# One loop of expert pairs for experts 2 to 29 in a streaming mixture-of-experts block

**Profile.** How to read it: one execution, slowest core, us unless ns; L and a number is a source line. 1 busy time by engine, 2 the same in 40 slices (tenths; PEclk the granted TensorE clock), 3 DMA queues, 4 the chain that set the end, 5 groups by cost and what they waited for, 6 DMA issues and landing times.

```text
span 1026.2 us, 11169 instructions
## 1 busy us (share of the span) xinstructions
PE 978.7 (95%) x4610; PEld 418.4 (41%) x4610; DVE 215.3 (21%) x472; ACT 104.8 (10%) x181; POOL 8.5 (1%) x27
## 2 busy tenths in 40 slices
PE   9999999999999999899999999999999989898996
PEld 7685534343434333333434343433334333332432
DVE  2234423121121211121212112121112121120121
ACT  2251200000000000000000000000000000000102
POOL 0010000000000000000000000000000000000000
PEclk9999999999999999999999999999999999999999
DMA  9967799999999999999999999999999999999995
GB/s 337 420 274 291 266 383 427 429 428 429 428 429 429 429 429 427 428 427 426 429 429 429 429 429 429 427 429 429 428 428 429 428 427 429 429 429 427 427 426 215
DMA packets 35392, 418.51 MB, mean 408 GB/s; under 512 B 4364, under 2 KB 5032, under 8 KB 10152
## 3 DMA queue, kind: packets, MB, share of 16 engines
q1 hardware_dynamic: 33584, 417.09, 96.7%
q10 hardware_dynamic: 1784, 1.08, 0.4%
HBM read 417.10 MB, written 1.05 MB: 407 GB/s over the span
## 4 chain that ended last, share of the span: by engine, by line
PE 69%; DMA 25%; DVE 3%; issue 2%; ACT 1%; SPq 0%; DVEq 0%; ACTq 0%
PE bank L1349 56%; DMA ring<-in_w_gate_up_dram 13%; PE acc L1349 12%; DMA ring<-in_w_down_dram 12%; DVE area L1160 1%; DVE area L1157 1%; PE bank L1751 1%; DVE area L1096 1%; DMA ring<-in_w_in_dram 1%; ACT wpool L745 1%; DVE sel L858 0%; DVE area L1164 0%; ACT late L819 0%; PE bank L1582 0%; DVE masks L1073 0%
## 5 line engine op out<-in xcount | busy, mean ns | idle before, releaser
L1349 PE MATMUL bank<-ring,area 128*64 128x512 f32 (+1 forms) x1832 | 411.5, 594 | 13.4 <-DMA ring<-in_w_gate_up_dram 13.4
L1349 PEld LDWEIGHTS bank<-ring,area 128*64 128x64 f32 (+1 forms) x1832 | 132.1, 138 | 283.9 <-issue 254.1
L1349 PE MATMUL bank<-ring,wpool 128*64 128x512 f32 x864 | 192.3, 596 | 11.4 <-DMA ring<-in_w_down_dram 6.6
L1154 DVE TENSOR_SCALAR area<-bank 128x512 f32<-128x512 f32 x31 | 21.4, 692 | 444.2 <-PE bank L1349 444.2
L1349 PEld LDWEIGHTS bank<-ring,wpool 128*64 128x64 f32 x864 | 59.8, 137 | 123.9 <-issue 107.9
L741 ACT ACTIVATE bank<-area 128x512 f32<-128x512 f32 x32 | 19.2, 602 | 495.2 <-DVE area L1154 495.2
L1349 PE MATMUL bank<-masks,xres 128*128 128x128 f32 x492 | 66.0, 287 | 2.1 <-DVE masks L1073 0.3
L1349 PEld LDWEIGHTS bank<-masks,xres 128*128 128x128 f32 x492 | 60.4, 196 | 17.7 <-issue 16.6
L1178 DVE COPY wide<-bank 64x512 f32<-64x512 f32 x30 | 20.8, 694 | 198.9 <-PE bank L1349 192.6
L1349 PE MATMUL acc<-wide,masks 128*128 128x512 f32 x120 | 55.5, 606 | 0.0
L1349 PE MATMUL bank<-area 128*64 128x512 f32 (+2 forms) x228 | 47.0, 559 | 0.6 <-DVE area L931 0.5
(11 more groups left out here) (195 smaller groups left out, 429.1 us busy)
## 6 DMA issues: line engine op xcount, KB each, us to landing
ring<-in_w_gate_up_dram SPq DMA_DIRECT2D x113, 2048.0 KB, 24.5
ring<-in_w_down_dram SPq DMA_DIRECT2D x54, 2048.0 KB, 25.6
area<-in_w_gate_up_dram SPq DMA_DIRECT2D x13, 2048.0 KB, 18.9
late<-in_w_down_dram SPq DMA_DIRECT2D x5, 2048.0 KB, 17.2
ring<-in_w_down_dram SPq DMA_DIRECT2D x6, 1024.0 KB, 41.9
ring<-in_w_in_dram SPq DMA_DIRECT2D x8, 512.0 KB, 9.9
ring<-in_w_in_dram SPq DMA_DIRECT2D x4, 1024.0 KB, 17.1
ring<-in_w_out_dram SPq DMA_DIRECT2D x4, 1024.0 KB, 15.7
```

The costliest lines, as they stand in the source:

```text
L1154: v.tensor_scalar(gatec, gbank[:], LIMIT, None, ALU.min).then_inc(gc, 1)
L1349: return t.matmul(o, l, r, start=start, stop=stop, skip_group_check=True)
```

**Starting point.**

| what | value |
|---|---|
| device time, median of 3 (range) | 1027.93 us (1027.42 to 1028.03) |
| span of the profiled execution | 1026.2 us |
| device time of the profiled execution itself | not recorded beside its span |
| PE / DVE / ACT busy | 978.7 / 215.3 / 104.8 us |
| HBM read | 417.10 MB |
| mean granted TensorE clock | 0.998 |
| PE waits for gate and up weights | 13.4 us in 14 waits |
| PE waits for down weights | 6.6 us in 5 waits |

**Task.**

```python
def reference(x, ...):                       # x: (1, 256, 1024), one layer
    h = rms_norm(x, norm1_g)
    proj = h @ w_in                          # 1024 x 2048: q, k, v (8 heads of 64), u (512)
    sb = rms_norm(stick_breaking_attention(q, k, v), sb_norm_g)
    pool = multiscale_pool(u, w_pool, pool_scale)
    x = x + concat(sb, pool) @ w_out
    x = x + moe_ffn(rms_norm(x, norm2_g))
    return rms_norm(x, final_norm_g)

def moe_ffn(h):                              # 32 experts, 256 tokens, 4 experts for each token
    gates = softmax(top_4(h @ w_router + b_router))
    ...                                      # each expert sees the tokens that chose it
def expert_ffn(xb, e):                       # gate_up: 1024 x 2048, down: 1024 x 1024
    gu = xb @ w_gate_up[e] + b_gate_up[e]
    gate, up = min(gu[:, :F], 7), clip(gu[:, F:], -7, 7)
    return ((up + 1) * gate * sigmoid(1.702 * gate)) @ w_down[e] + b_down[e]
```

**Modification.** The pair loop over 22 places now covers experts 2 to 29, 14 iterations in place of 5. The four-expert loop over 16 places and the written-out experts 28 and 29 are gone; experts 30 and 31 stay written out. The loads of the last pair take the places that the pair of experts 28 and 29 gives free, in the order of that pair's use, ten of them before its end and two in halves while expert 30 runs. The matrices that the last pair needs (`pick_one`, `scat_one`, `info_of_each`, `final_gain`) are made in the last pair itself. The diff, cut to its core:

```diff
-    BODY = 4
-
-
-    PAIRS = 5
-    FIRST = 2 + 2 * PAIRS
-    NLOOP = (NE - FIRST) // BODY
-    PER_PAIR, PER_BODY = 2 * PER_EXPERT, BODY * PER_EXPERT
+    PER_PAIR = 2 * PER_EXPERT
+    PAIRS = NE // 2 - 2
+    LAST_E = NE - 2
     EXTRA = 6
     PLACES = RING + EXTRA
...
-    ROUND = [PAIR_PLACES[p] for p in (0, 1, 2, 3, 4, 8, 9, LAST)]
-    assert len(FIRST_PLACES) == PER_PAIR and sorted(ROUND) == list(range(0, RING, 2))
-    assert PER_BODY % RING == 0 and UP_CHUNKS == 8 and DOWN_CHUNKS == 4 and (NE - FIRST) % BODY == 0
-
-
-    def slot_of(n, stage="ring"):
+    assert len(FIRST_PLACES) == PER_PAIR and UP_CHUNKS == 8 and DOWN_CHUNKS == 4
+
+
+    def slot_of(n, stage):
 
         if stage == "first":
             return FIRST_PLACES[n]
-        if stage == "pair":
-            return PAIR_PLACES[n // 2] + n % 2
-        return ROUND[n // 2 % len(ROUND)] + n % 2
+        return PAIR_PLACES[n // 2] + n % 2
...
-    LAST_LOADS = [(0, c, 24 + c) for c in range(0, 8, 2)]
-    LAST_LOADS += [(1, c, 32 + c if c < 4 else None) for c in range(0, 8, 2)]
-    LAST_LOADS += [(r, 8 + c, 36 + 4 * r + c) for r in range(2) for c in (0, 2)]
-    LAST_SINGLE = 40
+        return (first_signals(pair) + pair_signals(pair, n // 2 + 1)
+                + (PAIR_PLACES[SINGLE_LOAD] // 2 == pair))
+
+
+
+    LAST_LOADS = [(r, c) for r in range(2) for c in range(0, 8, 2)]
+    LAST_LOADS += [(r, UP_CHUNKS + c) for r in range(2) for c in (0, 2)]
+    LAST_PLACES = [PAIR_PLACES[p] for p in (0, 1, 2, 3, 4, 6, 7, 8, 9, LAST, 0, 1)]
+    LAST_SINGLE = 10
...
-            def ring_loads():
-
-                e = FIRST - 2
-                for j, place_of in enumerate(ROUND):
-                    p = LAST if j == len(ROUND) - 1 else PAIR_PLACES.index(place_of)
-                    if p > SHARED and j == SHARED:
-                        sp.wait_ge(chunks_used, e * PER_EXPERT + 2 * SHARED + 2)
+            def last_loads():
+
+                e = LAST_E - 2
+                m = 0
+                for p in range(LAST + 1):
+                    if p == SHARED:
+                        sp.wait_ge(chunks_used, e * PER_EXPERT + 2 * p + 2)
                         load_pair(e, LAST)
-                    sp.wait_ge(chunks_used, e * PER_EXPERT + 2 * p + 2)
-                    load_two(FIRST + j // 6, j % 6 * 2, place_of)
-
-            def load_expert(e, m0, begun=0):
-
-                for c in range(begun, PER_EXPERT, 2):
-
-                    sp.wait_ge(chunks_used, e * PER_EXPERT + (c + 1) - (RING - 1))
-                    load_two(e, c, slot_of(m0 + c))
+                    elif PAIR_PLACES[p] != RING + 4:
+                        sp.wait_ge(chunks_used, e * PER_EXPERT + 2 * p + 2)
+                        r, c = LAST_LOADS[m]
+                        load_two(LAST_E + r, c, LAST_PLACES[m])
+                        m += 1
+                for m in range(LAST_SINGLE, len(LAST_LOADS)):
+                    r, c = LAST_LOADS[m]
+                    for n in range(2):
+                        sp.wait_ge(chunks_used, LAST_E * PER_EXPERT + 2 * (m - LAST_SINGLE) + n + 1)
+                        load_one(LAST_E + r, c + n, LAST_PLACES[m] + n, last_in[m - LAST_SINGLE] if n else None)
 
             first_loads()
             with sp.Fori(0, PAIRS - 1) as i:
                 pair_loads(i * 2 + 2)
-            ring_loads()
-            for r in range(1, BODY):
-                load_expert(FIRST + r, r * PER_EXPERT, max(0, RING - PER_EXPERT) if r == 1 else 0)
-            with sp.Fori(0, NLOOP - 2) as i:
-                for r in range(BODY):
-                    load_expert(i * BODY + (FIRST + BODY + r), r * PER_EXPERT)
-
-            base = NE - BODY
-            for r in range(2):
-                load_expert(base + r, r * PER_EXPERT)
-            base *= PER_EXPERT
-            for r, c, m in LAST_LOADS:
-                if m is None:
-
-                    load_two(base // PER_EXPERT + 2 + r, c, RING + c - 4)
-                elif m < LAST_SINGLE:
-                    sp.wait_ge(chunks_used, base + m + 2 - RING)
-                    load_two(base // PER_EXPERT + 2 + r, c, slot_of(m))
-                else:
-                    for n in range(2):
-                        sp.wait_ge(chunks_used, base + m + n + 1 - RING)
-                        src = rows_of(NE - 1, c + n, 1)
-                        dst = place(slot_of(m) + n).rearrange("p (s f) -> p s f", s=src.shape[1])
-                        sp.dma_start(dst, src).then_inc(
-                            last_in[(m - LAST_SINGLE) // 2] if n else chunk_in[slot_of(m) // 2], 16)
+            last_loads()
             sp.wait_ge(fin, 1)
...
-            def pair_before_last():
-                q = NE // 2 - 2
-
+            def last_pair():
+                q = NE // 2 - 1
+                used = q * PER_PAIR
 
                 for r in range(2):
                     for tt in range(TT):
                         for b in range(2):
                             d = v.tensor_scalar(pick_one[r][:, tt, b * SLOTS:(b + 1) * SLOTS],
                                                 iota[:, 1:SLOTS + 1],
-                                                rank[:, tt, 2 * q + 2 + r:2 * q + 3 + r], None,
-                                                ALU.is_equal)
+                                                rank[:, tt, 2 * q + r:2 * q + r + 1], None, ALU.is_equal)
                 d.then_inc(pick_ok, 1)
-                pick_scaled(q + 1)
-                e = 2 * q
-                clamped(e, e * PER_EXPERT + UP_CHUNKS)
-                choose_bias(e + 1)
-                dve.wait_ge(comb_ok, q)
-                scatter_matrix()
+                clamped(NE - 2, used + UP_CHUNKS)
+                choose_bias(NE - 1)
                 dve.wait_ge(info_ok, q + 2)
...
-                with act.Fori(0, NE // 2 - 3) as q:
+                with act.Fori(0, PAIRS) as q:
                     for r in range(2):
                         fast_expert(q * 2 + (2 + r), r)
-                fast_expert(NE - 4, 0)
-                fast_expert(NE - 3, 1, True)
                 fast_sigmoid(NE - 2)
                 fast_hidden(NE - 2)
+                last_gains()
                 act.wait_ge(hT_c, NE - 1)
...
+                        if r == 1 and k == KD // 2:
+                            pe.wait_ge(gain_c, 2)
+                            pe.wait_ge(pick_ok, NE // 2 + 1)
+                            info_of_each(NE // 2 - 1)
...
                 pe.wait_ge(sel_ok, e + 1)
-
-                pe.wait_ge(gain_c, 2)
                 add_bias(BG, 0)
                 add_bias(BU, 64)
                 pe.wait_ge(xb_ok, NE // 2)
                 up(0)
                 combine(NE // 2 - 2)
                 turn_hidden(e)
+                final_gain()
...
-            def fast_body(i, experts=BODY, last=False):
-                for r in range(experts):
-                    fast_expert(i, r, i * 2 + (FIRST // 2 + r // 2), "ring", last)
+                    down_step(c, chunk_wait(i, m0 + UP_CHUNKS + c, "pair"))
 
             with pe.If(roomy):
                 first_pair()
                 with pe.Fori(0, PAIRS) as i:
                     for r in range(2):
-                        fast_expert(i, r, i + 1, "pair")
-                with pe.Fori(0, NLOOP - 1) as i:
-                    fast_body(i)
-                fast_body(NLOOP - 1, 2, True)
+                        fast_expert(i, r, i + 1)
                 last_pair()
```

More of the change, by code:

```diff
@@ L735, in last_gains @@
                     act.wait_ge(gain_ok, c + 1)
-                    a.activation(fgrow[:, c * HALF:(c + 1) * HALF], (BY, BU)[c][:], ACT.Copy).then_inc(
+                    a.activation(fgrow[:, c * HALF:(c + 1) * HALF], (BY, BM)[c][:], ACT.Copy).then_inc(
                         gain_c, 1)
@@ L750, in rows_out, with fast_expert @@
                 a.activation(ypair[lo:lo + SLOTS, 0:HALF], BY[0:SLOTS, :], ACT.Copy).then_inc(y_lo, 1)
-            def fast_expert(e, r, gains=False):
+            def fast_expert(e, r):
                 fast_sigmoid(e)
-                if gains:
-                    last_gains()
                 fast_hidden(e)
@@ L1207, in pair_before_last @@
                 d.then_inc(scat_ok, 1)
[L1208 to L1220, removed]
+                used += 2 * UP_CHUNKS
                 clamped(NE - 1, used)
@@ L1321, in _ @@
                 first_pair()
-                with dve.Fori(0, NE // 2 - 3) as i:
+                with dve.Fori(0, PAIRS) as i:
                     fast_pair(i + 1)
-                pair_before_last()
                 last_pair()
@@ L1687, in chunk_wait @@
                 else:
-                    between = 16 * (pair_signals(slot // 2) if stage == "pair" else PER_BODY // RING)
-                    pe.wait_ge(chunk_in[slot // 2], i * between + 16 * loads_of(m, stage))
+                    pe.wait_ge(chunk_in[slot // 2],
+                               i * (16 * pair_signals(slot // 2)) + 16 * loads_of(m, stage))
                 return slot
```

(53 more changed lines are left out.)

**Predicted.** The prediction took the weight stream to bound the stretch. The shared load's landing at 978.3 plus 66 us of work behind it gave 1044.4, or 1046 us in device time, range 1041 to 1050, slower at 0.91.

**After the run.** New time over old: 1.0197, so slower.

The changed kernel takes 1048.19 us (median of 4, 1047.74 to 1049.32) against 1027.98 us for the kernel before (4 runs, 1027.42 to 1028.14). The ratio is 1.0197, with a 95% interval of 1.0185 to 1.0210: slower by 20.2 us. The profiled execution took 1047.8 us and spans 1045.8 us.

A forecast was written before the change was run, and what follows sets the result against it.

The forecast's parts named there:

- The stream bounds the stretch and ends when it did, about 1013: Four-expert and pair loops: weights arrive at 428 GB/s, 58.8 us a pair against TensorE's 54.7; stream still ends about 1013.
- The lead becomes progress only behind the loop: At pair-loop waits about 24.5 us of later weights have landed; TensorE uses that lead only on entering the 16-place loop.
- The shared load of experts 28 and 29: End of the changed loop: this load lands nine pair periods after 449.5, at about 978.3, with 66 us behind it.
- The rest: Behind that load: 3.6 us down projection, 60 us last pair and end, about 2.5 us moved gain and slot matmuls.
- The other side: Longer loop: TensorE draws the lead down, last pair still follows the stream, time stays 1027.5 us; chance of same 0.06.

**Why the prediction was right.**

The main cause is the order in which SyncE issues loads, not the size or cost of the loop. Two loads of every pair share one place, and each is issued behind five loads that are used after it. When TensorE waits for such a load, the five others, 24.5 us of the stream, have landed unused. (In the changed kernel the wait that ends at 949.35 is for a load issued at 923.83; the last of the five issued before it, at 918.91, took 25.5 us and so had landed by 944.4.) In the loop TensorE never makes use of that lead. Code that loads in order of use lets it run on: it then needs 54.7 us for a pair against the stream's 58.8 and gains 4.1 us with each pair. The kernel before had ten pairs behind the loop, the changed one only the last pair. With the changed kernel's loop and work kept, and only its loads put in order of use step by step over the last five iterations, the time was 1028.13 us, that of the kernel before (ratio 1.0003, 0.9993 to 1.0012). That shows the cause.

Point by point:

- *The stream bounds the stretch and ends when it did, about 1013.* Right: 428 GB/s in both, the last weights by 1013 us in both. The Trainium skill, DMA: Bandwidth & Descriptors, section Bandwidth, gives 425 GB/s for a 16 MB transfer from HBM on a single core. The trace agrees, with 428 GB/s for 2 MB loads one behind the other.
- *The lead becomes progress only behind the loop.* Right. (In the kernel before, TensorE ran free of load waits up to 738.48, not 735 as the forecast read.) It goes in steps: with nine iterations of the pair loop in place of five, the kernel before took 1027.94 us, since five more pairs and the last were enough to catch up; with eleven it took 1034.03; with fourteen, the change, 1048.19. A fixed price for an iteration would have given 1037 and 1041.5 for the first two. The sizes fit too, as an estimate from the two numbers above: a lead of 24.5 us at 4.1 us a pair takes six pairs, which nine iterations leave, the last pair counted; eleven leave four, so some 8 us stay lost (measured 6), and fourteen leave one, so some 20 (measured 20.2).
- *The shared load of experts 28 and 29 lands at about 978.3 and sets when TensorE can go on.* The landing was right: it came at 978.6. The trace shows no wait for it, because TensorE reached it at 978.98, 0.3 us later still; the last wait stands half a pair earlier, at 949.35. Behind that wait a halved clock stretched 16 matmuls from 3.65 to 5.35 us. At full clock TensorE would have been there 1.7 us sooner, at about 977.3, and would have waited for the load (an estimate from these rows). So the step held, and the clock moved the result by 0.3 us. With this load alone brought forward the kernel took 1046.10 us: of the 20.2 us it is worth 2 at most.
- *The rest: 3.6 us, then 64.1 less 4 us of waits plus 2.5 us of moved work.* From the start of the last pair to the end the changed kernel took 63.3 us, against 62.5 in the sum. The moved work measured 2.05 us (the matmuls of `final_gain`) and 1.05 us (those of `info_of_each`, for the slots), 3.1 in place of 2.5. Without it 60.2 us are left, close to the 60 of the sum, but in part by luck: the waits for loads in the last pair of the kernel before add up to 2.5 us (0.68, 1.23 and 0.58) and not to 4. Of the other 1.4 us, 0.75 are four bias matmuls that took 1.88 us there and 1.13 here; why is open. With the loads in order the moved work cost nothing: all of it still ran in the last pair at 1028.13 us.
- *The other side, that TensorE draws the lead down inside the loop.* It did not: a wait of 2.3 us still stood at 949.35, like the 2.33 us at 420.80.

The sum gave 1046 us and the run 1048.19. Of the missing 2 us, 0.3 are the load's landing, 0.3 TensorE's arrival behind it, 0.8 the last pair and the end, and 0.7 come from the median, which stands 2.4 us above the profiled span and not 1.7.

The waits that come back once in each expert look like a shortage of buffers. The Trainium skill, Perfetto Trace Analysis, section Identifying Performance Opportunities, says that consistent bubbles can mean that there isn't enough SBUF for the next tile. Here no run bears that out: TensorE waits 3.6 us a pair in the loop with 22 places (919.99 and 949.35) and 3.3 us in the one with 16, and another order of the same loads into the same places removed the cost. A loop with a place of its own for each of the twelve loads was not run, so it is not shown whether more room would have done the same.

**What to carry to other kernels.**

When a stream is saturated in every slice, ask how far behind it the consumer stands when it ends: the last wait, plus all the work behind it, sets the time, and a lead that has landed but cannot be used is lost unless code that follows in order of use turns it into progress. Loads should be issued in the order in which they are used, above all in the last pairs; but while loads are held back to get there, enough others must be in flight, or the queue runs empty. Such a change of order is best brought in step by step, at the rate at which the consumer gains on the stream.

**What the hardware showed that was not expected.**

Holding back five loads in one step, in the first iteration of the loop, stopped the stream for about 20 us (0 GB/s from 190 to 200 us) and cost all of it, 1048.63 us, though TensorE stayed busy through that stretch: a stream that sets the end loses each gap, however early. Where TensorE sets the end, a gap is free: with only the last late load of the changed kernel brought forward, the stream ended 7 us later, at 1020.2, and no wait for weights stands behind 948.96.

TensorE's clock fell behind some waits. In the changed kernel the 16 matmuls after the 2.32 us wait at 949.35 took 5.35 us in place of 3.65, and the granted clock from 949 to 955 us was 0.72 of full speed on average, that is partly 1.2 GHz and partly 2.4 GHz, where it was 1.00 from 946 to 949. Waits of the same length did not all do this (3.65 us after 2.37 us in the kernel before). Inside the loop such a stretch is hidden, because the next wait gets shorter by it, as at 450.42, where none is left. At 978.98 it was nearly so too: of the 1.7 us lost only 0.3 counted, since the next load landed at 978.6. With that load brought forward and no such stretch behind the last wait, the time was 1046.10 us in place of 1048.19. By these rows either of the two alone would have gained some 0.3 us (an estimate): at full clock TensorE waits for the load up to 978.6, and with the load there but the clock halved it comes as late as before. No run tried them apart.

```profile
946.00:949.00 3.00, 1.03 (x6) 0.14 (x2) 0.00 (x0) 0.00 (x0) 0.00 (x0) 1.00 1.01 431
949.00:955.00 6.00, 5.65 (x18) 1.76 (x20) 0.25 (x1) 0.25 (x1) 0.00 (x0) 0.72 1.02 434
```
